# A hybrid decoder layer with 32 experts: one whole transfer per expert for experts 11 to 27, and the neighbour quads' scatter and gather ahead of the gate and up products

**Trace summary.** How to read it: one execution, slowest core, us unless ns; L and a number is a source line. 1 busy time by engine, 2 the same in 40 slices (tenths; PEclk the granted TensorE clock), 3 DMA queues, 4 the chain that set the end, 5 groups by cost and what they waited for, 6 DMA issues and landing times.

```text
span 689.5 us, 8346 instructions
## 1 busy us (share of the span) xinstructions
PE 628.1 (91%) x3522; PEld 423.4 (61%) x3522; DVE 230.0 (33%) x520; ACT 143.6 (21%) x361; POOL 19.8 (3%) x22
## 2 busy tenths in 40 slices
PE   8999999999999999999999999888859399768996
PEld 4688867855787888888888854643333143314344
DVE  2015254544296562555510212631111010202223
ACT  2114224222331115121200001220110102101144
POOL 1000000000101110100000000300000000000000
PEclk9999999999999999999999999999998789979998
DMA  9921363243320306305309778989999999999901
GB/s 356 423 99 60 123 258 123 109 185 123 122 86 38 123 0 245 123 1 243 123 1 381 336 314 334 404 342 422 426 429 421 431 423 427 425 424 422 376 0 62
DMA packets 15878, 168.22 MB, mean 244 GB/s; under 512 B 1760, under 2 KB 2272, under 8 KB 3296
## 3 DMA queue, kind: packets, MB, share of 16 engines
q1 hardware_dynamic: 15840, 167.68, 59.5%
HBM read 166.62 MB, written 1.05 MB: 243 GB/s over the span
## 4 chain that ended last, share of the span: by engine, by line
PE 79%; DMA 16%; DVE 2%; ACT 1%; issue 0%; SPq 0%; DVEq 0%; ACTq 0%
PE ps L588 76%; DMA s_wslot<-w_expert 8%; DMA s_work<-w_expert 7%; DMA s_wslot<-w_gz 2%; PE ps L687 1%; DVE s_x L2059 0%; ACT s_work L1291 0%; PE ps L604 0%; PE ps L613 0%; ACT L1520 0%; ACT s_work L1446 0%; DVE s_work L1617 0%; SPq L514 0%; DVE s_work L1622 0%; PE ps L814 0%
## 5 line engine op out<-in xcount | busy, mean ns | idle before, releaser
L588 PE MATMUL ps<-s_aux,s_wslot 128*128 128x256 f32 (+1 forms) x1040 | 225.2, 380 | 0.6 <-ACT s_mid L1285 0.6
L588 PEld LDWEIGHTS ps<-s_aux,s_wslot 128*128 128x128 f32 (+1 forms) x1040 | 190.8, 188 | 29.6 <-issue 3.4
L588 PE MATMUL ps<-s_work 128*32 128x512 f32 (+9 forms) x280 | 76.4, 456 | 1.4 <-DVE s_work L1756 0.8
L588 PE MATMUL ps<-s_wslot,s_work 128*32 128x512 f32 (+1 forms) x304 | 69.1, 597 | 4.4 <-DMA s_work<-w_expert 3.5
L588 PE MATMUL ps<-s_mid,s_work 128*32 128x512 f32 x80 | 44.2, 716 | 15.3 <-DMA s_wslot<-w_expert 15.3
L588 PE MATMUL ps<-s_wslot,s_aux 128*128 128x512 f32 (+1 forms) x192 | 54.0, 435 | 1.5 <-DMA s_wslot<-w_gz 1.5
L588 PE MATMUL ps<-s_aux,s_work 128*32 128x512 f32 x80 | 38.2, 633 | 11.5 <-DMA s_work<-w_expert 11.5
L2053 DVE TENSOR_TENSOR s_kv_win<-s_kv_win,ps 128x256 f32<-128x256 f32 x8 | 3.4, 421 | 121.2 <-ACT s_kv_win L1472 121.2
L588 PE MATMUL ps<-s_mid,s_wslot 128*128 128x256 f32 x192 | 43.3, 380 | 0.0
L588 PEld LDWEIGHTS ps<-s_wslot,s_aux 128*128 128x128 f32 x192 | 28.8, 191 | 22.2 <-issue 20.5
L588 PEld LDWEIGHTS ps<-s_mid,s_wslot 128*128 128x128 f32 x192 | 36.3, 190 | 6.5 <-issue 1.8
(11 more groups left out here) (348 smaller groups left out, 678.1 us busy)
## 6 DMA issues: line engine op xcount, KB each, us to landing
s_wslot<-w_expert SPq DMA_DIRECT2D x13, 2048.0 KB, 19.3
s_wslot<-w_expert SPq DMA_DIRECT2D x19, 1024.0 KB, 16.2
s_wslot<-w_g SPq DMA_DIRECT2D x8, 2048.0 KB, 8.5
s_work<-w_expert SPq DMA_DIRECT2D x5, 2048.0 KB, 22.9
s_mid<-w_expert SPq DMA_DIRECT2D x5, 2048.0 KB, 18.4
s_wslot<-w_b SPq DMA_DIRECT2D x4, 2048.0 KB, 8.4
s_work<-w_expert SPq DMA_DIRECT2D x8, 1024.0 KB, 15.7
s_aux<-w_expert SPq DMA_DIRECT2D x4, 2048.0 KB, 17.2
```

What stands on the lines that cost most here:

```text
L588: return pe.matmul(out, lhsT, rhs, start=start, stop=stop, skip_group_check=True)
```

**Timings so far.**

- time, median of 3 runs: 691.33 us (690.28 to 692.49)
- the profiled execution: its time, its span: 691.37 us, 689.5 us
- TensorE busy (PE), share of the span: 628.1 us, 91%
- VectorE, ScalarE busy: 33%, 21%
- mean granted TensorE clock: 0.972 of full speed
- DMA from 460 to 640 us, in stretches of 20 us: 421 to 430 GB/s, DMA engines' busy share 1.00 to 1.02
- DMA from 640 to 660 us: 279 GB/s, share 0.67
- queue's waits at L514 (gate and up loads), from 400 us on: 105.9 us in 9 waits
- queue's waits at L521 (down loads), from 400 us on: 77.5 us in 7 waits

**Reference program.**

```python
MOE_GROUPS, MOE_EXPERTS_PER_GROUP, MOE_TOP_K, MOE_FF = 4, 8, 2, 256
def hier_moe(h, w_grp, w_exp, w_gate, w_up, w_down):
    # top-1 group, top-2 experts in it; comb[t, e] is the weight of expert e for token t
    ...
    for g in range(MOE_GROUPS):
        sl = slice(g * 8, (g + 1) * 8)
        a = jnp.einsum('td,edf->tef', ht, w_gate[sl])
        u = jnp.einsum('td,edf->tef', ht, w_up[sl])
        out = out + jnp.einsum('tef,efd,te->td', jax.nn.silu(a) * u, w_down[sl], comb[:, sl])
    return out
```

**Modification.** Experts 11 to 27 are loaded by one transfer each of all 6144 floats per partition, after one wait for the down products of the quad that was in the slot, in place of two transfers with a wait each. They count on the semaphore of the gate and up loads; the wait ahead of the down products counts only the other experts' down loads. From quad 1 on TensorE does the scatter of quad k-1 and the gather of quad k+1 ahead of the gate and up products of quad k, and VectorE accumulates ahead of the activation product. The last quad (k = 7) and the loads of experts 28 to 31 are as before.

```diff
+        WHOLE = range(11, 28)
...
-            for group in ((11, 12, 13), (14, 15, 16, 17), (18, 19, 20, 21), (22, 23, 24, 25), (26, 27)):
-                for e in group:
-                    load_gate_up(e)
-                for e in group:
-                    load_down(e)
-                if group[0] == 14:
+            for e in WHOLE:
+                sp.wait_ge(down_done, quad_ahead(e) + 1)
+                sp.dma_start(home(e)[:, 0:SLOT_E], w_exp[e, :, :]).then_inc(ld_gu[e // 4 % 2], 16)
+                if e == 17:
                     sp.wait_ge(down_done, 2)
                     sp.dma_start(late[:, 0:2560], a["w_ple_proj"]).then_inc(ld_ple, 16)
...
+            def down_loads(k):
+
+                return sum(e not in WHOLE for e in range(EXPERTS) if e // 4 <= k and (e // 4) % 2 == k % 2)
...
             def down(k):
                 pe.wait_ge(a_Tc, k + 1)
-                pe.wait_ge(ld_dn[k % 2], 64 * (k // 2 + 1))
+                pe.wait_ge(ld_dn[k % 2], 16 * down_loads(k))
...
             for k in range(QUADS - 1):
-                gate_up(k)
-                if k >= 1:
+                if k == 0:
+                    gate_up(0)
+                    gather(1)
+                else:
                     scatter(k - 1, 0)
                     scatter(k - 1, 1)
-                gather(k + 1)
+                    gather(k + 1)
+                    gate_up(k)
                 scatter_matrix(k, first=k == 0)
                 act_T(k)
                 down(k)
...
             for k in range(QUADS - 1):
-                expert_act(k)
                 if k >= 1:
                     accumulate(k - 1, 0)
                     accumulate(k - 1, 1)
+                expert_act(k)
                 copy_scatter_matrix(k)
```

**Estimate beforehand.** The prediction took DMA transfers to bound the stretch, with the queue running empty at each refill. Gaps put at 14 us in all, taken as 12 for overlap, gave 703.5 us, between 696 and 709.

**After the run.** Change in run time: +2.2%.

The kernel after took 706.79 us (median of 4 runs, 706.23 to 708.97), the kernel before in the same runs 691.91 us. The ratio is 1.022, with a 95% interval of 1.019 to 1.026: slower by about 15 us. The profiled execution took 706.23 us with a span of 704.4 us, against 689.5 us before.

A forecast was written before the change was run, and what follows sets the result against it.

The forecast's parts named there:

- transfers bound it: From 460 to 640 us: DMA engines move 421 to 430 GB/s without a pause, 7.4 us per expert, 29.6 per quad.
- fewer transfers of the same bytes save nothing: Expert loads from 460 to 640 us: the bytes stay, so one transfer fewer per expert saves nothing.
- 14.8 us of bytes are queued: At each refill, when a quad's fourth expert has landed: only the two experts behind it are queued, 14.8 us.
- 16.5 to 18.7 us: Until the next loads flow: gate and up 7.1 to 9.3, steps 2.8, down product 3.7, transfer start 2.9 us.
- the gaps at the six refills: Idle DMA time: about 4 us at expert 11, 2, 1, 4 and 2 at the following quads, 2 at expert 30.
- the 14 that the prediction gave: Stated total of the DMA gaps over all refills: 14 us in all.
- not 2.8: At each refill: 2.8 us from ScalarE's step at 640.9 to the down product at 643.65.
- not 2.9: At each refill: a first transfer needs about 2.9 us beyond its bytes.
- Some of it may overlap, so I take 12: Total over the refills: the 14 us of gaps cut to 12, as some may overlap.
- could save time only after the last landing: TensorE's new order: can save time only after the last down weights land at 643.65 us, where nothing is changed.
- some 7 us per refill: Scatter and gather first shortens the way to the down products by some 7 us, already counted in the gaps.
- the gaps would be larger without it: At each refill: without scatter and gather first, the gap of 1.7 to 3.9 us would be larger.

**Why the prediction was right, and where it missed.**

**The main cause.** The change made the kernel 15 us slower because the DMA engines, which had never paused in the expert stretch, ran out of queued loads at nearly every refill (the batch of expert loads that goes out when a quad's products have freed its slots): their rate from 460 us to the last down weights fell from 425 to 398 GB/s, 13.7 us without bytes, where there had been 0.9. Over eight traced executions (the kernels before and after, and five others with only the order, the waits or the transfers changed, one of them traced twice) the added span follows this idle time within 3 us, from 1 to 53 us. As all of them move the same bytes, that agreement is in part bookkeeping; that the wait and the order of the queue cause the idle time is shown by the runs below.

**What bounds the stretch.** The prediction said that transfers bound it and that fewer transfers of the same bytes save nothing. Transfers do bound it: with the new order on TensorE and VectorE alone and the loads of before, the rate was 426 GB/s and the time 693.3 us. The second half holds nearly: in four stretches between the gaps (513 to 540, 546 to 573, 578 to 606 and 609 to 632 us) the engines moved 426 to 437 GB/s with whole transfers and 424 to 428 before, which comes to an estimated 1.4 us.

**Why the queue runs dry.** The prediction said that, when a quad's fourth expert has landed, 14.8 us of bytes are queued (two whole experts), and that the gate and up products, the steps to the down products, these and the start of a transfer take 16.5 to 18.7 us. This is the mechanism. With the new order, two transfers per expert in the groups of before, and nothing added but the wait for the down products ahead of both, the kernel took 711.2 us in place of 693.3: only 4.9 us of loads were then queued behind the down weights, which landed 26 us after the refill was issued. With the same waits and transfers issued in pairs of experts, so that more is queued behind those weights, it took 698.9 us. So the wait opens the gap, and how large it is depends on how much is queued behind the last weights that the releasing products need.

**The gaps one by one.** The prediction put the gaps at the six refills at 4, 2, 1, 4, 2 and 2 us. These terms add up to 15 us, not to the 14 that the prediction gave. The windows that fell showed 4.5, 2.5, 4.0, 1.1 and 2.0 us; at the refill of 542 us, where the 1.3 MB of another load stood in the queue as well, the rate from 540 to 546 us was 385 GB/s, which is 0.6 us. Together they are 14.7 us. Two terms under them were off, in opposite directions, so that part of this agreement is luck. From the end of the gate and up products to the down products it took 1.9 us (504.09 to 505.97), not 2.8: the row used, from the last quad of before, also held other products of TensorE (from 641.72 to 642.58) and ended with the wait for the last landing. And the first whole transfer after a dry queue landed 11.7 us after its issue, 4.3 beyond its bytes at 425 GB/s, not 2.9. The Trainium skill, "DMA: Bandwidth & Descriptors", section "Anatomy of one DMA — SWDGE (gpsimd) path", gives a fixed 2.0 us plus the bytes at 436 GB/s for transfers issued by GpSimd; worked out for 3.15 MB that is an estimate of 9.2 us. These loads are issued by SyncE, and the measured 11.7 us, with two more transfers issued right behind, decides.

**The steps that failed.** "Some of it may overlap, so I take 12": so the prediction cut its sum of 14 us. The 14.7 us measured show no such overlap, and the prediction came out at 703.5 us where 706.8 was measured. The other miss is that it saw no cost in TensorE's new order, which it said could save time only after the last landing. With its scatter and gather done early, TensorE now stands still for 8.7 us before the last quad's weights land, where before it was 1.5 us: its granted clock was 0.57 in the 7 us before them and 0.77 during the gate and up products, a mix of the levels 1.2 and 2.4 GHz, where before these ran at 1.00. That stage, from gate and up to down products, took 11.7 us in place of 10.0. The order alone made the kernel slower by a factor of 1.003 (1.0017 to 1.0045), with 1.0 us more span. The Trainium skill, "TensorE: Matmul & The Clock Gate", section "HAM oscillation — how this bites in real kernels", tells of matmul tiles that each start cold after a wait for transfers; the traces here agree, with 64 gate and up products in 7.1 us where TensorE had stood still for 0.6 and 1.7 us, and in 8.9 to 9.9 us after it had for 7.5 to 8.7 us. In the ring this happened at three refills (9.2, 9.9 and 8.9 us), so the clock is up to 2.8 us of such a gap.

**What the order was worth.** The prediction said that the new order saves some 7 us per refill and that the gaps would be larger without it. With whole transfers and the old order the kernel took 743.9 us (one execution), span 742.1 against 704.4: 38 us over five refills, 7.5 each. So the transfers' half of the change costs 53 us of span, and the order gives back 38 of them, on a path that only the new wait had put in the chain.

**What stays open.** With the bytes in the order of the change but two transfers per expert, two traced executions took 699.4 and 700.5 us, with 8.6 and 9.6 us of idle; three others took 703.0 to 705.3 us. Why these were longer was not traced, and so it is not shown how much of the 15 us, if any, comes from waiting for a whole expert where its gate and up part would do.

**What to carry to other kernels.**

When a ring of buffers feeds a stretch that is bound by transfers, count at each refill the bytes still queued behind the last weights that the releasing work needs, and compare their time with that work plus the start of a transfer. Joining two transfers also joins their waits: the joined one starts at the later release. And a shorter path on an engine that waits anyway is worth something only where a refill hangs on it; elsewhere it only makes that engine stand still longer, which here cost about 1 us through a lower clock.

**What the runs showed of the hardware.**

The first 3.15 MB transfer into a dry queue landed 11.7 us after its issue and the next two 7 us apart (18.6 and 25.4 us after theirs), though the engines moved 436 GB/s from 488 to 500 us. So the first of a batch pays some 4 us that the others hide. Part of it lies at the end of a transfer: from 508.5 to 510.5 us the engines moved next to nothing (0, 82, 0 and 49 GB/s in stretches of 0.5 us), though the last of these three loads landed only at 511.5 us. A queue can thus stand dry before its last load is seen to land. The granted clock of the last quad's gate and up products, 0.77 in place of 1.00, made these 64 products take 8.95 us where the kernel before needed 7 us, and since the down weights had landed by the time the down products could start, this went into the end.
